# Eight VectorE steps, six weight slots and eight value tiles in the first stage of a two-layer attention and convolution block

## What was changed

- The ring of weight slots grows from 3 to 6. The later layer takes over the six semaphores and waits for each slot's last reader.
- The rows `c` and `c_ctx` are no longer loaded to 128 partitions (512 KB each): one row each is loaded and TensorE spreads it by a product with ones; ScalarE applies SiLU on the way out of PSUM.
- The context shift sum moves from GpSimd and ScalarE to VectorE, beside the latent one. The modulation of the tokens moves from ScalarE to VectorE. The modulation of the core's window moves from GpSimd to ScalarE.
- Eight of the ten value tiles, two to a PSUM bank, are accumulated inside the eight steps; the last two follow behind the queries.
- The transfers are issued in another order, the scale product of step kt + 2 stands behind the key step, and the queries' rotary turn stands ahead of the keys' addition.

```diff
-    RING = 3
+    RING = AT_RING            # 6
+STEP_TILES = 8
+STEP_BANKS = (0, 1, 6, 7)
 # on_sync
+        for n in range(2):
+            sp.dma_start(rows[n], io["c_rows"][n:n + 1, :]).then_inc(row_in, 16)
         for kt in range(KT):
             load_unit(("first", kt, 1))
             if kt == 0:
-                for row, name, came in ((row_c, "c", row_in), (row_ctx, "c_ctx", ctx_in)):
-                    sp.dma_start(row, io[name].partition_broadcast(P).rearrange("p a n -> p (a n)")
-                                 ).then_inc(came, 16)
+                sp.dma_start(keep.vec[:], io["vec"]).then_inc(const_in, 16)
             load_unit(("first", kt, 0))
...
             sp.dma_start(xs[:, kt % XS, :], io["x_t"][kt]).then_inc(x_in[kt % XS], 16)
+            if kt == 0:
+                load_kv(("k", 0))
+                load_kv(("v", 0, 0))
+            if kt == 2:
+                load_kv(("v", 0, 1))
 # on_tensor
+        def spread_row(n):
+            for half in range(2):
+                last = nc.tensor.matmul(ps[:, STEP_BANKS[2 * n + half], :], ones[:], rows[n][:, half * BANK:(half + 1) * BANK],
+                                        start=True, stop=True)
+            last.then_inc(row_spread, 1)
+        for n in range(2):
+            spread_row(n)
         pe.wait_ge(c_done, 1)
         scale(0)
+        scale(1)
         for kt in range(KT):
-            for ahead in ((1, 2) if kt == 0 else (kt + 2,)):
-                if ahead < KT:
-                    pe.wait_ge(mod_ready, 2 * ahead - 1)
-                    scale(ahead)
             pe.wait_ge(h_hi_done, kt + 1)
             pe.wait_ge(h_lo_done, kt + 1)
...
             last = key_step(kt)
...
+            if kt + 2 < KT:
+                scale(kt + 2)
...
-            for tile in range(VHALF - 1):
-                value_step(kt, tile, ps[:, value_banks[tile], 0:PAIR])
+            for tile in range(STEP_TILES):
+                last = early_value(kt, tile)
...
         queries(0)
-        for f in range(3):
-            values(1, f)
+        for n, tile in enumerate(range(STEP_TILES, KEYT)):
+            for kt in range(KT):
+                last = value_step(kt, tile, ps[:, 2, n * PAIR:(n + 1) * PAIR])
 # on_scalar
         for kt in range(KT):
-            act.wait_ge(ctx_mul, kt + 1)
-            nc.scalar.activation(ctx_product[kt % 2], ctx_product[kt % 2], ACT.Copy,
-                                 accum_out=shift[:, kt, 1:2]).then_inc(ctx_sums, 1)
...
-            for a, cols in ((0, slice(0, L)), (1, slice(L, LT))):
-                nc.scalar.activation(xs[:, kt % XS, cols], xs[:, kt % XS, cols], ACT.Identity,
-                                     scale=mod0[:, kt, 1, a:a + 1],
-                                     bias=mod0[:, kt, 0, a:a + 1]).then_inc(h_done, 1)
             act.wait_ge(h_done, 2 * kt + 2)
             nc.scalar.activation(h_hi[:, kt, :], xs[:, kt % XS, :], ACT.Copy).then_inc(h_hi_done, 1)
 # on_gpsimd
-        for kt in range(KT):
...
-            nc.gpsimd.tensor_mul(ctx_product[kt % 2], unit_tile(("first", kt, 0)), row_ctx).then_inc(ctx_mul, 1)
...
+        for u in KV[0:3]:
+            split_low(u)
 # on_vector, for kt in range(KT)
+            dve.wait_ge(scale_sums, kt + 1)
...
+            wait_unit(dve, ("first", kt, 0))
+            for n, row in enumerate((row_c, row_ctx)):
...
+                nc.vector.scalar_tensor_tensor(out=shift_scratch, in0=unit_tile(("first", kt, 0)), scalar=1.0, in1=row,
+                                               op0=ALU.mult, op1=ALU.mult,
+                                               accum_out=shift[:, kt, n:n + 1]).then_inc(shift_sums, 1)
...
+            for a, cols in ((0, slice(0, L)), (1, slice(L, LT))):
+                nc.vector.tensor_scalar(xs[:, kt % XS, cols], xs[:, kt % XS, cols], mod0[:, kt, 1, a:a + 1],
+                                        mod0[:, kt, 0, a:a + 1], ALU.mult, ALU.add).then_inc(h_done, 1)
+            split_low(kt)
```

More of the change, by code:

```diff
@@ L49 @@
 PAIR = 2 * DV
+AT_RING = 6
+STEP_TILES = 8
+STEP_BANKS = (0, 1, 6, 7)
 VHALF = KEYT // 2
@@ L153, in attention @@
         mean_w = m.sb("mean_w", [P, P])
+        ones = m.sb("ones", [1, P])
         c_cols = m.sb("c_cols", [P, KT, 2])
@@ L176, in attention @@
         shift_scratch = v[:, D // PAIR:2 * D // PAIR, :].rearrange("p a n -> p (a n)")
-        ctx_product = [straight[:], turned[:, 0:D]]
         z_s = turned
-        const_in, c_in, row_in, ctx_in, lam_in_sem, rope_in, win_in = m.sems(
-            "const_in c_in row_in ctx_in lam_in rope_in win_in")
+        rows = (straight[0:1, :], turned[0:1, 0:D])
+        const_in, c_in, row_in, lam_in_sem, rope_in, win_in = m.sems("const_in c_in row_in lam_in rope_in win_in")
         unit_in = [m.sem(f"unit_in{n}") for n in range(RING)]
+        keep.unit_in, keep.unit_loads = unit_in, [len(UNITS[n::RING]) for n in range(RING)]
         kv_in = [m.sem(f"kv_in{n}") for n in range(2)]
         x_in = [m.sem(f"x_in{n}") for n in range(XS)]
-        (set_done, c_done, row_done, scale_sums, shift_sums, ctx_mul, ctx_sums, mod_used, mod_ready, h_done, h_hi_done,
-         h_lo_done, win_done, kv_hi, kv_lo) = m.sems("set_done c_done row_done scale_sums shift_sums ctx_mul ctx_sums mod_used "
-                                                     "mod_ready h_done h_hi_done h_lo_done win_done kv_hi kv_lo")
+        (set_done, c_done, row_spread, row_done, scale_sums, shift_sums, mod_used, mod_scale, mod_shift, h_done, h_hi_done,
+         h_lo_done, win_done, kv_hi, kv_lo) = m.sems("set_done c_done row_spread row_done scale_sums shift_sums mod_used "
+                                                     "mod_scale mod_shift h_done h_hi_done h_lo_done win_done kv_hi kv_lo")
         (lam_mul, lam_sum, lam_exp, lam_ready) = m.sems("lam_mul lam_sum lam_exp lam_ready")
@@ L205, in unit_tile, with wait_last_unit @@
             return unit[:, at_unit[u] % RING, :]
+        def wait_last_unit(eng, slot):
+            last = UNITS[slot::RING][-1]
+            if last[0] == "q":
+                eng.wait_ge(q_ready, last[1] + 1)
+            else:
+                eng.wait_ge(z_ready, last[1] + 1)
+        keep.wait_last_unit = wait_last_unit
         def wait_unit(eng, u):
@@ L227, in load_unit @@
                     else:
-                        sp.wait_ge(shift_sums, old[1] + 1)
-                        sp.wait_ge(ctx_mul, old[1] + 1)
+                        sp.wait_ge(shift_sums, 2 * old[1] + 2)
                 elif old[0] == "mod":
@@ L265, in on_sync @@
             sp.dma_start(xs[:, kt % XS, :], io["x_t"][kt]).then_inc(x_in[kt % XS], 16)
-        sp.dma_start(h_win[:], io["x_win"]).then_inc(win_in, 16)
-        sp.dma_start(lam_in[:], io["lam"].partition_broadcast(P).rearrange("p a b n -> p (a b) n")
-                     ).then_inc(lam_in_sem, 16)
+            if kt == 0:
[3 more added lines that the diff above has]
+                load_kv(("v", 0, 1))
+            if kt == KT - 3:
+                sp.dma_start(h_win[:], io["x_win"]).then_inc(win_in, 16)
+                sp.dma_start(lam_in[:], io["lam"].partition_broadcast(P).rearrange("p a b n -> p (a b) n")
+                             ).then_inc(lam_in_sem, 16)
         load_unit(("q", 0))
@@ L327, in scores @@
                 if g == 0:
-                    pe.wait_ge(v_copied, 3)
+                    pe.wait_ge(v_copied, 6)
             if 4 * g + s > 0:
@@ L433, in scale @@
             wait_unit(pe, ("first", kt, 1))
+            if kt > 0:
+                pe.wait_ge(mod_scale, kt)
             for n in range(KT):
@@ L437, in scale, with early_value @@
             last.then_inc(scale_sums, 1)
-        value_banks = (6, 7, 0, 1, 2)
+        def spread_row(n):
[3 more added lines that the diff above has]
+            last.then_inc(row_spread, 1)
+        def early_value(kt, tile):
+            bank, at = STEP_BANKS[tile // 2], tile % 2 * PAIR
+            cols = slice(kt % 4 * PAIR, (kt % 4 + 1) * PAIR)
+            tok = slice(tile * P, (tile + 1) * P)
+            for part, (h, w) in enumerate(((h_hi, wv_hi), (h_hi, wv_lo), (h_lo, wv_hi))):
+                last = nc.tensor.matmul(ps[:, bank, at:at + PAIR], h[:, kt, tok], w[:, kt // 4, cols],
+                                        start=(kt == 0 and part == 0 and tile % 2 == 0),
+                                        stop=(kt == KT - 1 and part == 2 and tile % 2 == 1), skip_group_check=True)
+            return last
+        pe.wait_ge(set_done, 1)
+        pe.wait_ge(row_in, 32)
+        for n in range(2):
+            spread_row(n)
         pe.wait_ge(c_done, 1)
         scale(0)
+        scale(1)
         for kt in range(KT):
-            for ahead in ((1, 2) if kt == 0 else (kt + 2,)):
-                if ahead < KT:
-                    pe.wait_ge(mod_ready, 2 * ahead - 1)
-                    scale(ahead)
             pe.wait_ge(h_hi_done, kt + 1)
@@ L456, in on_tensor @@
                 last.then_inc(k_ready, 1)
+            if kt + 2 < KT:
```

(111 more changed lines are left out.)

## What the kernel has to compute

```python
silu_c, silu_cc = silu(c), silu(c_ctx)                     # two rows of 1024
shift,  scale,  gate  = split(silu_c  @ mod_w[0] + mod_b[0], 3)
cshift, cscale, cgate = split(silu_cc @ mod_w[0] + mod_b[0], 3)
h  = x   * (1 + scale)  + shift                            # 1024 x 1024
hc = ctx * (1 + cscale) + cshift                           # 256 x 1024
q = rope(h @ w_q); k = rope(h @ w_k); kc = hc @ w_k        # 8 heads, 2 x 64
v = h @ w_v;       vc = hc @ w_v                           # 8 heads, 128
# scores of the core's queries over 1280 keys, two softmaxes, their difference times v
```

## Baseline

| what | before |
|---|---|
| time, median of 3 runs | 534.87 us |
| span of the profiled execution, slowest core (core 4) | 527.6 us |
| spans of the 8 cores | 521.4 to 527.6 us |
| TensorE, VectorE, ScalarE, GpSimd busy in the span | 465.0, 345.9, 250.4, 171.4 us |
| mean granted TensorE clock, core 4 | 0.950 |
| keys of head 0 begin to be copied out (ScalarE) | 75.32 us |
| first scores of head 0 begin on TensorE | 96.79 us |
| transfers of the first 85 us | 21.52 MB, 253 GB/s |

### Profiler output for the unedited kernel

How to read it: one execution, slowest core, us unless ns; L and a number is a source line. 1 busy time by engine, 2 the same in 40 slices (tenths; PEclk the granted TensorE clock), 3 DMA queues, 4 the chain that set the end, 5 groups by cost and what they waited for, 6 DMA issues and landing times. The chain is left out here.

```text
span 527.6 us, 7911 instructions; the slowest of 8 cores (521.4 to 527.6 us)
## 1 busy us (share of the span) xinstructions
PE 465.0 (88%) x3140; PEld 428.5 (81%) x3140; DVE 345.9 (66%) x452; ACT 250.4 (47%) x450; POOL 171.4 (32%) x116
## 2 busy tenths in 40 slices
PE   2398979996999999999999999999978979999293
PEld 2397879785889789979989979989858969999292
DVE  0365547569688777797777787756533453969934
ACT  2566553334523723733723733724623146758522
POOL 1667453024045015055015055013013035754113
PEclk9998989997899999999999999999987999999688
DMA  6999791144174030366030354021078355997001
GB/s 204 313 258 305 215 295 41 41 132 156 71 200 160 0 137 26 121 179 180 1 131 30 121 171 148 1 81 41 2 259 277 111 208 151 270 241 218 0 2 40
DMA packets 21205, 73.09 MB, mean 139 GB/s; under 512 B 2736, under 2 KB 4144, under 8 KB 21040
## 3 DMA queue, kind: packets, MB, share of 16 engines
q1 hardware_dynamic: 21168, 72.58, 45.1%
HBM read 72.05 MB, written 0.52 MB: 138 GB/s over the span
## 5 line engine op out<-in xcount | busy, mean ns | idle before, releaser
L305 PE MATMUL keep_ps<-at_wv_hi,at_h_hi 128*128 128x256 f32 x320 | 92.0, 288 | 1.1 <-ACT at_v L557 1.1
L305 PE MATMUL keep_ps<-at_wv_lo,at_h_hi 128*128 128x256 f32 x320 | 90.8, 284 | 0.0
L305 PE MATMUL keep_ps<-at_wv_hi,at_h_lo 128*128 128x256 f32 x320 | 90.8, 284 | 0.0
L584 ACT ACTIVATE at_prob<-keep_ps,at_peak 79x1280 f32<-79x1280 f32 x32 | 42.5, 1327 | 88.9 <-DVE at_peak L786 49.0
L711 POOL TENSOR_SCALAR at_prob<-at_prob,at_weight 79x1280 f32<-79x1280 f32 x16 | 21.4, 1336 | 172.9 <-DVE at_weight L795 172.6
L786 DVE TENSOR_REDUCE at_peak<-keep_ps 79x1 f32<-79x1280 f32 x32 | 47.5, 1486 | 45.3 <-PE keep_ps L335 45.3
L305 PEld LDWEIGHTS keep_ps<-at_wv_hi,at_h_hi 128*128 128x128 f32 x320 | 61.3, 191 | 2.0 <-ACT at_v L557 1.3
L305 PEld LDWEIGHTS keep_ps<-at_wv_hi,at_h_lo 128*128 128x128 f32 x320 | 62.3, 195 | 0.0
L305 PEld LDWEIGHTS keep_ps<-at_wv_lo,at_h_hi 128*128 128x128 f32 x320 | 61.3, 191 | 0.0
L296 PE MATMUL keep_ps<-at_h_hi,at_wk_hi 128*128 128x512 f32 (+1 forms) x192 | 50.6, 373 | 4.5 <-DVE at_h_lo L774 4.5
L1102 PE MATMUL keep_ps<-cf_h,cf_unit 128*128 128x158 f32 (+1 forms) x384 | 50.8, 296 | 3.7 <-ACT cf_h L1263 3.7
(11 more groups left out here) (183 smaller groups left out, 904.8 us busy)
## 6 DMA issues: line engine op xcount, KB each, us to landing
cf_unit<-in_w_f SPq DMA_DIRECT2D x40, 512.0 KB, 5.7
at_unit<-in_mod_t SPq DMA_DIRECT2D x32, 512.0 KB, 5.1
at_unit<-in_w_f SPq DMA_DIRECT2D x16, 512.0 KB, 3.6
st_xs<-in_x_t SPq DMA_DIRECT2D x8, 640.0 KB, 8.0
at_unit<-in_w_scale SPq DMA_DIRECT2D x8, 512.0 KB, 7.5
at_unit<-in_w_shift SPq DMA_DIRECT2D x8, 512.0 KB, 5.9
at_kv_raw<-in_w_k SPq DMA_DIRECT2D x8, 512.0 KB, 5.6
at_kv_raw<-in_w_v SPq DMA_DIRECT2D x8, 512.0 KB, 5.0
```

The source lines that it names most:

```text
L305: last = nc.tensor.matmul(out, h[:, kt, tok], w[:, kt // 4, cols], start=(kt == 0 and part == 0), stop=(kt == KT - 1 and part == 2))
L584: nc.scalar.activation(prob[0:QROWS, buf, :], ps[0:QROWS, 0:3, :].rearrange("p b n -> p (b n)")[:, 0:LT], ACT.Exp, bias=peak[0:QROWS, s:s ...
```

## Timing with the edit

Run time went up by 3.4%.

| | before | after |
|---|---|---|
| time, median of 4 runs each, first chip | 535.5 us (534.8 to 536.7) | 554.11 us (553.42 to 554.45) |
| ratio | | 1.0341, 95% interval 1.0317 to 1.0365 |
| span of the profiled execution | 527.6 us (core 4) | 552.4 us (core 5) |
| mean granted clock of the cores | 0.948 to 0.955 | 0.878 to 0.885 |
| first scores' maximum on VectorE, mean of 8 cores | 97.9 us | 98.8 us |

The change is slower by 18.6 us. The three last rows split the 24.6 us by which the cores' mean span grew between the profiles: 0.9 us in the first stage that the change rewrote, 16.1 us in the seven heads behind it, 7.6 us in the last head and the second layer. The instructions of the two latter parts did not change.

What follows compares the result with a forecast made beforehand. The first stage was taken as bound by VectorE's chain of steps, then the rotary chain, not TensorE. Gains of 2 + 3.5 - 2 us, and a little for prefetch, made 4.5 us: 530.4 us, range 525.5 to 536.

Steps and rivals of the forecast that it cites:

- the time of the heads behind the first scores: Unchanged code after the first stage: no term beyond a little gain from deeper weight prefetch in the first head.
- The other way out: First stage: VectorE steps of 8.2 us, keys ending 7 us later, about 540 us; slower at all had chance 0.15.
- The start, first residual ended at about 19 us: Start of the first stage: first residual ends at about 19 us instead of 26.7, without row copy or GpSimd product before it.
- Seven us for a step on VectorE: Key steps of the first stage: one VectorE chain of 7 us a step, no faster than 6.4 before.
- The 2 us set down for GpSimd's three residuals: Key steps of the first stage: 2 us in all for three residuals GpSimd still makes beside the seven steps.
- Keys of head 0 done 2 us earlier, scores 18 us behind them: End of the first stage: steps end at about 70 us, 2 earlier; scores some 18 us after the keys instead of 21.6.
- the 2 us set down for a TensorE that starts slowly: At the first scores: about 2 us of the gain given back by a TensorE that has been idle.
- The 3.5 us that were to be won behind the keys: Between last key step and first scores: 3.5 us won because the rotary chain alone counts.
- Deeper prefetch helps by 1 us: First head: deeper weight prefetch adds a little, taking the summed gain from 3.5 to 4.5 us.

## Afterwards

### Why the prediction was wrong

The forecast was 530.4 us, 4.5 us less than before. The measured 554.11 us lies outside its range, and on the other side.

**Main cause.** The clock. On the first chip the changed kernel runs TensorE at a granted clock of 0.81 of full speed from about 104 to 267 us, on all eight cores, in code that did not change. The seven heads there take 16.1 us longer than in the profile of before, which has no 0.81; that is most of the 18.6 us. On a further chip it took 553.45 us against 536.03 before, and in one execution there the six cores held at 0.81 in this stretch took 296.1 to 297.2 us for the seven heads, the two others 281.4 and 284.5: the stretch costs a core 12 to 16 us. On a chip whose profiles show no 0.81 the same changed kernel took 533.79 us against 530.21 before, 0.8% more.

A second stretch at 0.81, from about 462 us to the end, adds 7.6 us to the profile. It is not put down to the change: the timed executions of before were by estimate 5 to 7 us longer than the profiled one, about the price of this stretch, and the kernel of before with three value tiles thinned out behind the queries shows 0.81 there too (446 to 470 us and later, on another chip). No trace shows it in a timed execution of before.

The step of the forecast that failed is the time of the heads behind the first scores. It priced the stage up to the first scores and took the unchanged code behind it at its old time, but for a gain of 1 us by prefetch; that this code could run at a lower clock had no term. The other way out that it named, steps of 8.2 us and about 540 us, did not come either: the steps took 6.9 us.

The Trainium skill, "TensorE: Matmul & The Clock Gate", section "Seeing it yourself", describes a peak-current limit that takes a whole die to 13/16 of the clock and holds it while the load lasts. The level agrees (0.81). The rest does not: in the changed kernel pairs of cores were taken, four, three, two or one of the four pairs in an execution, and the level ended near 267 us under an unbroken load.

**What in the change brings it.** On the chip with 553.45 us 14 of 20 pairs of cores were held at 0.81 over long stretches (mean clock below 0.90 on both) in the changed kernel and 2 of 28 in the kernel of before beside it, so the change brings it there. Not by the six weight slots: with three of them the kernel took 553.25 us, and 11 of 16 pairs were held. Two candidates stay open. One is the restart: TensorE now idles 7 us ahead of the first scores, and 0.81 follows 3 to 6 us after it is back at full clock. The other is the load of the steps, which hold eight value tiles instead of five. With the idle stretch filled by 60 products, with three of the eight tiles left out of seven steps, and with five tiles in the steps and five behind the queries, no run took 550 us; but these ran on chips where the unaltered changed kernel either was not timed (539.51, 540.8 and 540.99 us for the three) or did not show the level (533.07 and 535.5 us for the first two beside its 533.79). Other parts of the change, as the order of the transfers and the work on VectorE, were not tried alone. None of the three was tried on a chip that holds the changed kernel. An idle stretch put into the kernel of before did not bring it (median 537.33 us, before 537.87; 2 of 40 pairs held, before 5 of 108), on a chip where it was not shown that it would come.

**The start, first residual ended at about 19 us: wrong by 4.6 us.** It ended at 23.6 us. Two pieces had no price. Spreading the two rows by float32 products took TensorE from 3.9 to 11.0 us, and the first scale product, which now stands behind it, another 3.6 us, all at the pace of a TensorE that has just set in (the same 16 instructions take 1.8 us later on); VectorE starts at 14.6 us. And GpSimd's first residual slowed VectorE's second sum to 3.17 us.

**Seven us for a step on VectorE: right.** Undisturbed steps take 6.9 us, with 1.14 us for the modulation that was estimated at 1.0. It treats 1280 elements in two instructions, the residual with its two inputs takes 1.49 us for them in one. Less 0.22 us for each instruction, what one on two columns takes (an estimate), that is 0.70 against 1.27 us. This agrees with the Trainium skill, "VectorE: DVE Perf Modes", section "Mode 2×_2P — use both read ports for one tensor", by which a float32 operation with one input in SBUF runs at twice the rate of one with two. The 2 us set down for GpSimd's three residuals were mis-sized: about 2 us each, 6 in all, one of them in the start above.

**Keys of head 0 done 2 us earlier, scores 18 us behind them: the first wrong, the second right.** The last residual ended at 75.8 us instead of 70, after 71.6 before. ScalarE began to copy the keys at 79.25 us, before 75.32, and the first scores followed 18.1 us later, at 97.4; before it was 21.5 (the forecast has 21.6). Of the 2 us set down for a TensorE that starts slowly 1.1 show at the first maximum, which stands 2.4 us behind the first score product, before 1.4. The 3.5 us that were to be won behind the keys were won and spent ahead of them: the first scores' maximum stands at 98.8 us on average, 0.9 later than before.

**Deeper prefetch helps by 1 us: not seen.** On the chip without the level the seven heads took 283.1 us, before 280.6 (on the first chip). The loss lies on cores where VectorE waits for modulation weights: four cores with 5.7 to 6.9 us of such waits took 283.3 to 287.9 us, the other four 279.9 to 281.3. The four that wait also end last (530.3 to 531.6 us, the others 525.0 to 526.1), so they set the 0.8% there. With six slots eight transfers go out within 5 us once one blocked issue lets go (148.6 to 153.8 us on the core that ends last), and the transfers of modulation weights need 9.7 to 11.5 us from issue to landing on all eight cores (median of the eight issued from 140 to 200 us; before 4.0 and 5.0 on two cores), so this alone does not tell the four apart. That three slots would take this loss away is supported by one core, 5.0 us of waits with six slots and 1.9 with three, and not shown.

### What to carry to other kernels

Ask of a change that empties or fills TensorE what the clock will be behind it, and read the clock of every core in the unchanged code before blaming the changed code: here almost all of the loss stood there. Compare the span of a profile with the times of the runs before splitting a difference by it: here that of before was 5 to 7 us too short for them. Time a kernel on more than one chip where its cores' clocks differ between executions; 3.4% on one chip was 0.8% on another. Moving work into an engine's idle time wins nothing if a serial chain on another engine (here VectorE, 6.9 us a step) starts later by as much.

### What the runs showed of the hardware

- A third level of TensorE's granted clock, 0.81, beside 1.00 and 0.50. In the changed kernel it falls on pairs of cores; on the first and fourth chip it lasted about 160 us at its first coming there, in altered forms on the second mostly 4 to 28 us, and on the third no profile had it.
- Three sums over 1024 float32 columns with two inputs, each 1.2 us alone, took 3.2 to 3.3 us while GpSimd subtracted two tiles of the same size (2.7 to 3.2 us). Each ended 1.1 us behind the end of GpSimd's instruction, nearly the time that it takes alone, as if it had got almost nowhere before.
- Spreading one row of 1024 float32 values over 128 partitions by TensorE took 3.6 to 3.75 us at the start of the kernel, where the load of one broadcast row took 7.2 us to land before.
